# The second tile's expert choices one step later, with four score buffers, and the gate rows' load behind the first step's gathers

### What does this kernel compute?

```python
def peer_ffn(h, w_query, sub_keys, u, v):
    q = (t @ w_query).reshape(n_tok, PEER_HEADS, 2, PEER_HALF)
    s = jnp.einsum('thpd,hpnd->thpn', q, sub_keys).astype(jnp.float32)
    s_top, i_top = lax.top_k(s, PEER_TOPK)
    cand_s = (s_top[:, :, 0, :, None] + s_top[:, :, 1, None, :]).reshape(n_tok, PEER_HEADS, PEER_TOPK * PEER_TOPK)
    cand_i = (i_top[:, :, 0, :, None] * PEER_N_KEYS + i_top[:, :, 1, None, :]).reshape(n_tok, PEER_HEADS, PEER_TOPK * PEER_TOPK)
    best_s, best_pos = lax.top_k(cand_s, PEER_TOPK)
    experts = jnp.take_along_axis(cand_i, best_pos, axis=-1)
    gates = jax.nn.softmax(best_s, axis=-1).astype(h.dtype)
    ...
    def block(args):
        tb, eb, gb = args
        act = jax.nn.gelu(jnp.einsum('td,thkd->thk', tb, jnp.take(u, eb, axis=0)), approximate=False)
        return jnp.einsum('thk,thkd->td', gb * act, jnp.take(v, eb, axis=0))
```

### What does the change do?

VectorE chooses for a head of the second tile one step after its scores are made, at picks 10 to 14 of the next step: none in step 0, the last one in step 8. Four score buffers hold the scores (two are new, in rows of `mod_rows` that are free then). The counts that ScalarE and GpSimd wait for go by the new order of choices. In the first and third phase, GpSimd's wait for the residual and its load of the gate rows move behind the gathers issued in step 0; VectorE waits for these rows only ahead of their use in step 9.

```diff
+SCORE_BUFS = 4
...
+        def scores_of(r):
+
+            r %= SCORE_BUFS
+            return head_scores[:, r, :] if r < 2 else route_at(0, 2, 2 * N_KEYS)[:, r - 2, :]
...
+        def chosen_late(f, i):
+
+            return [(f, 1, i - 1)] if 1 <= i <= PEER_HEADS else []
+
+        chosen_no = {}
+        for f in range(len(PHASES)):
+            if f != 1:
+                chosen_no[f, 0, 0] = len(chosen_no)
+            for i in range(PHASE_STEPS):
+                for one in routed_before(f, i) + chosen_late(f, i):
+                    chosen_no[one] = len(chosen_no)
+        route_by_no = {r: one for one, r in route_no.items()}
...
-                if r >= 2:
-
-                    act.wait_ge(idx_ready, r - 1)
-                act.activation(head_scores[:, r % 2, :], bank[b][:, 0:2 * P], ACT.Copy).then_inc(bank_drained[b], 1)
+                if r >= SCORE_BUFS:
+
+                    act.wait_ge(idx_ready, chosen_no[route_by_no[r - SCORE_BUFS]] + 1)
+                act.activation(scores_of(r), bank[b][:, 0:2 * P], ACT.Copy).then_inc(bank_drained[b], 1)
 
             def gate(g):
 
-                act.wait_ge(best_ready, route_no[step_of(g)] + 1)
+                act.wait_ge(best_ready, chosen_no[step_of(g)] + 1)
...
-                    pool.wait_ge(idx_ready, route_no[step_of(g)] + 1)
+                    pool.wait_ge(idx_ready, chosen_no[step_of(g)] + 1)
+                    if not prev and i == 1:
+                        pool.wait_ge(residual_ready, (LAT_TILES, TILES + LAT_TILES)[PHASES[f][0]])
+                        gate(PHASES[f][0], 5, 1 if f == 0 else 0)
...
-                pool.wait_ge(residual_ready, LAT_TILES)
-                gate(0, 5, 1)
                 experts(0, False, False)
                 experts(1, True, True)
...
-                pool.wait_ge(residual_ready, TILES + LAT_TILES)
-                gate(1, 5, 0)
                 experts(2, False, True)
...
                 largest(top[:, half, :], top_at_u[:, half, :],
-                        head_scores[:, r % 2, half * N_KEYS:(half + 1) * N_KEYS], rest_scores[:, half, :])
+                        scores_of(r)[:, half * N_KEYS:(half + 1) * N_KEYS], rest_scores[:, half, :])
...
-                if not prev:
-                    dve.wait_ge(gate_loads, (16 * 3, 16 * 5)[layer])
                 for i in range(PHASE_STEPS):
                     g = f * PHASE_STEPS + i
-                    ahead = routed_in(f, i)[0]
+                    ahead = chosen_late(f, i)
                     before = routed_before(f, i)
                     for k in range(TOPK):
                         m = g * TOPK + k
                         if i == 9 and k == 0:
+                            if not prev:
+                                dve.wait_ge(gate_loads, (16 * 3, 16 * 5)[layer])
                             add_y(f, 0)
```

### What does the profiler show before the change?

The page is one execution under the profiler, slowest core; times in us unless marked ns, Lnnn a source line. Parts: engine busy times, 40 slices in busy tenths (PEclk is TensorE's granted clock), DMA queues, the critical chain, the costliest instruction groups (busy, mean ns, idle before and its releaser), DMA issues.

```text
span 2760.9 us, 28796 instructions
## 1 busy us (share of the span) xinstructions
PE 1961.3 (71%) x9697; PEld 759.1 (27%) x9697; DVE 1685.7 (61%) x4065; ACT 611.2 (22%) x1607; POOL 1660.9 (60%) x1601
## 2 busy tenths in 40 slices
PE   3988867888767766767577776788856676656565
PEld 0443433433221212323122122135432231111110
DVE  1156489898744557987756444335469878554443
ACT  0123222323221222221222112231121212211211
POOL 2000067777777777777777777400047777777774
PEclk8998979888777878887789786798787886657767
DMA  9167489999999999999999999741159999999997
GB/s 347 47 228 283 149 320 391 382 401 401 399 382 407 410 409 406 387 404 405 408 409 408 406 408 407 303 168 46 61 201 363 398 384 375 385 380 409 409 409 304
DMA packets 284848, 938.69 MB, mean 340 GB/s; under 512 B 29280, under 2 KB 53872, under 8 KB 283808
## 3 DMA queue, kind: packets, MB, share of 16 engines
q0 software_dynamic: 225520, 819.01, 75.7%
q1 hardware_dynamic: 59184, 117.84, 11.7%
HBM read 935.60 MB, written 1.15 MB: 339 GB/s over the span
## 4 chain that ended last, share of the span: by engine, by line
PE 27%; POOL 26%; DMA 21%; issue 13%; DVE 12%; ACT 1%; DVEq 0%; SPq 0%; POOLq 0%; ACTq 0%
POOL work L1534 14%; POOL work L1525 12%; DMA work<-in_peer_v,work 10%; DMA work<-in_peer_u,work 8%; PE bank L964 8%; PE bank L769 4%; DVE work L2089 4%; PE bank L928 3%; PE bank L601 3%; PE bank L544 2%; DMA wring<-in_ada_w 1%; PE bank L881 1%; PE bank L637 1%; DVE att_stat L1742 1%; DVE bank L2060 1%
## 5 line engine op out<-in xcount | busy, mean ns | idle before, releaser
L964 PE MATMUL bank<-work,diag 64*64 64x512 f32 x6144 | 1010.3, 758 | 636.7 <-DMA work<-in_peer_v,work 370.3
L2089 DVE CUSTOM_DVE_ANT_0 work<-work 128x1024 f32<-128x1024 f32 x768 | 935.3, 1225 | 611.0 <-DMA work<-in_peer_u,work 605.0
L1534 POOL DMA_INDIRECT work<-in_peer_v,work x768 | 815.0, 1061 | 263.7 <-issue 189.7
L1525 POOL DMA_INDIRECT work<-in_peer_u,work x768 | 802.7, 1045 | 244.7 <-issue 232.7
L964 PEld LDWEIGHTS bank<-work,diag 64*64 64x64 f32 x6144 | 208.3, 156 | 1295.0 <-DMA work<-in_peer_v,work 804.7
L1397 ACT ACTIVATE diag<-cst,mod_rows 128x64 f32<-128x64 f32 x768 | 216.7, 338 | 396.4 <-DVE mod_rows L2048 219.4
L928 PE MATMUL bank<-wring,work 128*128 128x256 f32 x768 | 217.7, 446 | 4.8 <-ACT work L1143 4.3
L928 PEld LDWEIGHTS bank<-wring,work 128*128 128x128 f32 x768 | 170.6, 228 | 89.6 <-issue 61.3
L769 PE MATMUL bank<-wring,work 128*128 128x512 f32 (+1 forms) x352 | 164.1, 607 | 12.8 <-DMA wring<-in_gla_w_in 6.1
L1506 POOL DMA_DIRECT2D mod_dram<-work x12 | 6.8, 568 | 263.4 <-DVEq L1650 184.1
L769 PEld LDWEIGHTS bank<-wring,work 128*128 128x128 f32 x352 | 66.7, 213 | 122.2 <-issue 107.4
(11 more groups left out here) (225 smaller groups left out, 1899.5 us busy)
## 6 DMA issues: line engine op xcount, KB each, us to landing
wring<-in_ada_w SPq DMA_DIRECT2D x24, 2048.0 KB, 10.5
wring<-in_peer_wq SPq DMA_DIRECT2D x24, 1024.0 KB, 14.3
wring<-in_gla_w_in SPq DMA_DIRECT2D x9, 2048.0 KB, 13.4
work<-in_peer_u,work POOLq DMA_INDIRECT x768, 8.2
work<-in_peer_v,work POOLq DMA_INDIRECT x768
wring<-in_attn_w_out SPq DMA_DIRECT2D x4, 2048.0 KB, 15.1
wring<-in_attn_w_in SPq DMA_DIRECT2D x3, 2048.0 KB, 13.7
wring<-in_gla_w_out SPq DMA_DIRECT2D x2, 2048.0 KB, 7.8
```

The lines of the kernel that those rows point to most:

```text
L964: mm = pe.matmul(bank[2 * s + r][c0:c0 + HALF, :], diag[rows, n % DIAGS, :], v_rows[rows, n % RING, half * WBLK:(half + 1) * WBLK], start= ...
L1525: pool.indirect_dma_start(u_rows[:, n % RING, :], None, expert_u, bass.IndirectOffsetOnAxis(idx[:, g % KEPT, k:k + 1], 0)).then_inc(u_in[n ...
L1534: pool.indirect_dma_start(v_rows[:, n % RING, :], None, expert_v, bass.IndirectOffsetOnAxis(idx[:, g % KEPT, k:k + 1], 0)).then_inc(v_in[n ...
L2089: dve.tensor_tensor_reduce(u_rows[:, m % RING, :], u_rows[:, m % RING, :], ffn_in[:, tiles[i // PEER_HEADS], :], 1.0, 0.0, ALU.mult, ALU.a ...
```

### How long did it take before?

| | |
|---|---|
| median of 3 executions | 2763.8 us (2760.35 to 2765.85) |
| profiled execution, its own time | 2762.68 us |
| span of its trace | 2760.9 us |
| TensorE busy | 1961.3 us (71%) |
| VectorE busy | 1685.7 us (61%) |
| GpSimd busy | 1660.9 us (60%) |
| ScalarE busy | 611.2 us (22%) |
| queue of the gathers | 819.01 MB, 75.7% of the 16 DMA engines' span |
| HBM read | 935.60 MB, 339 GB/s over the span |

### What was predicted before the run?

The prediction took the gathers to set the pace, with gains only at the first and third phase's starts: two times 3.3 + 9.4 = 12.7 us give 25, and 2 us were taken off, for 2740 us, range 2726 to 2753.

### Did it help?

New time over old: 0.9964, so close to no change.

| | before | after |
|---|---|---|
| median of 20 executions each | 2765.01 us | 2755.64 us |
| ratio of after to before, 95% interval | | 0.9964 (0.9951 to 0.9978) |
| profiled execution, its own time | 2762.68 us | 2755.99 us |
| span of its trace | 2760.9 us | 2754.2 us |

By the ratio the change made the kernel 0.36% faster, which is 10.0 us of 2765 (6.1 to 13.5). The forecast was 24 us, so the direction was right and the size was not.

A forecast was written before the change was run, and what follows sets the result against it.

The forecast's parts named there:

- the sum at a start: First step of the first and third phase: first weights 3.3 + 9.4 = 12.7 us sooner, 25 us for two starts.
- The first term: Starts of first and third phase: VectorE's first product, which had waited 3.3 us for its row, comes 3.3 us sooner.
- The second: Step 0 at the two starts: one choice fewer on VectorE, worth 9.4 us at each start.
- products can run into gathers that are not yet landed: At the starts, VectorE's products may wait for rows; 2 us taken off the gain for it.
- The start of the gathers: First phase: first gather can be issued 7.3 us sooner; only 3.3 us counted, as VectorE normalizes second-tile rows until 345.7.
- The cross-check: Traffic shortfall against 395 GB/s at the two starts, 12.7 and 5.6 us, plus some 5 us each of earlier start: 28.
- GpSimd's waits for VectorE: First phase's start: GpSimd's five waits for VectorE, 12.0 us together, were to shrink.
- The way to a slower kernel: Step 8's choice not hidden, 9.4 us in each of three phases, full DMA queues swallowing gain: 2774 us; slower, chance 0.03.

### Why was the prediction right in direction and more than double in size?

**Where the gain comes from: as forecast.** The prediction held that the gathers set the pace and that only the starts of the first and third phase can gain. In the traces GpSimd's issue of the 33rd u gather, the first one for step 2, counted from the end of the first choice, came 6.2 us sooner at the first start and 7.8 at the third, 14.0 together. The second phase, from the last v gather of the first to its own last, took 681.8 us before and 682.7 after, so it gained nothing. The kernel gained 10.0 us (6.1 to 13.5). A delay that held back the first product by 10.2 us at each start, put into the changed kernel, moved that gather by 16.7 us in all and the kernel by 17 us (11 to 23).

**The step that failed: the sum at a start.** The prediction said: VectorE's first product comes 3.3 us sooner, step 0 has one choice of 9.4 us less, so the first weights (VectorE's operation behind the 18th product, which TensorE's first work on v rows waits for) come 3.3 + 9.4 = 12.7 us sooner at each start, 25 in all. The first term held, 3.4 and 4.0 us. The second was mis-sized: the first weights came 6.3 and 6.5 us sooner in all. With the late choices alone they came 4.3 and 2.5 us sooner, not 9.4.

**The main cause.** The work taken off VectorE came back in large part as waits of VectorE: 6.3 us for gathered u rows at the third phase's start, and 6.4 us for products of TensorE at the first phase's. The prediction's sum allowed 2 us for the first kind and nothing for the second. VectorE had been the limit of the first step only by a few microseconds; with its choice gone, the arrival of the rows became the limit at the third start. In the changed kernel VectorE waited 6.3 us for rows there between the first product and the first weights. With the other choice of that step left out as well, another 9.4 us of work, its waits grew to 15.2 us and the first weights came at 48.0 us against 47.9: no sooner. With the v gathers moved behind the u gathers, the waits fell to 0.2 us and the same weights came at 41.2 us; that is the prediction's own kind of sum, 54.4 before less 4.0 of earlier start less 9.4 of choice, 41.0. The prediction had taken off 2 us in all for "products can run into gathers that are not yet landed"; at one start alone this cost 6.3.

How near the limit was can be worked out: in the kernel before, the 18th u gather of the third phase was issued 42.1 us behind the first choice's end. The changed kernel's 16th u row was issued at 2057.99 and multiplied at 2067.70, behind a wait for it, 9.7 us later. The first weights need 18 rows. With that time from issue to product, 42.1 + 9.7 plus 1.4 us for the last product and the weights is 53 us against 54.4, by estimate, whatever VectorE drops late in the step; only the sooner start of the gathers moves this bound. With nothing but the page of the profile before, which has 8.2 us from issue to landing, the same estimate gives 51.7 us. Either way some 1 to 3 us were to be had from VectorE's choice there, and not 9.4. The Trainium skill, "Perfetto Trace Analysis", section "DMA Instruction — SWDGE (GPSIMD)", says that the reported end of a DMA that GpSimd issues is the end of descriptor generation and not of the data's movement. The traces agree: the instruction takes 0.93 to 1.99 us, far less than the 8.2 us from issue to landing. "DMA: Bandwidth & Descriptors" of the Trainium skill, section "Anatomy of one DMA — SWDGE (gpsimd) path", fits 2.0 us plus the bytes over 436 GB/s for one DMA, by estimate 3.2 us for 0.5 MB. Here a gather is issued every 1.3 us or so while each takes 8.2 to land, so some six are in flight at a time, and the measured 8.2 decides.

**The first start** has another limit that the prediction did not name: pieces of the latent attention ride in its steps, and VectorE waits for TensorE's part of them. There were no such waits in the kernel before, 6.4 us in the changed kernel's trace, and 3.0 in the traces of two variants that start nearly alike (the last late choices moved to step 7; the u gathers first). The sum then comes out: 3.4 us of earlier start and 9.4 of choice less 6.4 of waits is 6.4 us, measured 6.3; less 3.0 it is 9.8, and those two measured 9.7. The granted clock in 340 to 390 us was 0.71 in the changed kernel and 0.80 and 0.83 in those two; their first weights came at 52.8 us instead of 56.2. That the clock is the cause of the 3.4 us fits the matmul times (36.86 and 32.13 us busy for 128 and 129 matmuls), and the variant with the other choice left out, at a clock of 0.73, had 5.5 us of these waits; but no run set the clock. VectorE's own work still counts there: in that variant the first weights came at 48.1 us, 8.1 sooner for 9.4 of work.

**The start of the gathers.** The prediction let them start 7.3 us sooner and counted 3.3; the gathers started 7.0 us sooner. The ninth waits for the first product and came 6.7 and 6.0 us sooner. With the gate rows' load moved alone, the kernel was 6.9 us faster (1.4 to 12.4); this term's 6.6 for two starts lies inside that.

**The cross-check failed the same way.** The prediction added up missing traffic to 28 us. It assumed that all of the shortfall against 395 GB/s could be filled. At the first start 390 to 440 us went from 295 to 337 GB/s only: v gathers still waited there for TensorE to free their slots, 5.4 us against 6.3 before, and TensorE can free none ahead of the first weights. At the third start 2070 to 2110 us went from 340 to 380.

**GpSimd's waits for VectorE, said to shrink, grew** from 12.0 us to 15.7. The two parts of the change pull apart here: with the late choices alone these waits fell to 3.6 us, as the prediction said, and with the gate rows' load moved alone they rose to 26.1. Gathers that start sooner fill the ring of eight slots sooner, and then wait for products.

**The way to a slower kernel, the choice in step 8,** did not show. In step 8 of the changed kernel VectorE, with the choice in it, still waited 5.4, 12.6 and 15.5 us for rows in the three phases (10.8, 18.2 and 22.3 before), and GpSimd did not wait for VectorE's products in steps 8 and 9. In the pair of traces the lead (how much sooner a gather is issued than in the kernel before) fell by 2.7 us between steps 8 and 10 of the first phase, but it fell by 2.3 us there with step 8 free of choices too. The kernel with step 8 free took 0.9953 of the time before (0.9937 to 0.9968) and the changed one 0.9964 (0.9951 to 0.9978); by the times alone, a small cost of step 8 is not excluded.

What stays open: whether the 4 us between the 14.0 us of lead and the 10.0 us measured is a loss. With variants of the change the lead at the 33rd gather was above the measured gain each time, by 0.3 to 10.3 us, but all leads are counted from the one trace of the kernel before. The third phase from its 33rd u gather on took 620.4 to 627.2 us in eight traces of the same work, and the interval is 7 us wide, so these runs can't tell.

### What carries over to other kernels?

Work taken off an engine at a pipeline's start is worth no more than the distance to the next limit: write down when each input can be there (for rows, the issue of the last gather needed plus the measured time from issue to landing) beside the engine's own sum, and take the latest. Judge a start by how far the stream that sets the pace has come, not by its first output: with the u gathers first, the first weights of the third phase came 6.7 us sooner than in the changed kernel, the 33rd gather 4.5 us later, and the kernel was no faster (0.9969 of the time before against 0.9964). And when a few microseconds are at stake, one pair of traces can mislead, as unchanged stretches scatter by as much.

### What did the runs show of the hardware?

A VectorE product of 128x1024 starts every 1.15 us when its rows are there, and every 2.57 us when it waits for rows of which every second gather brings one. Single executions of one kernel lay from 2743.46 to 2766.45 us around a median of 2755.64, and the granted clock of one stretch of 50 us at the first start was 0.71 and 0.80 in two traces with nearly the same matmuls in it (128 and 129). With 9.4 us less of work in the third phase's first step, VectorE waited 8.9 us more for rows there.
